# Hybrid decoder layer on eight cores: loads, history copies and RMS sums rearranged, and attention outputs transposed by DMA

### What does this kernel compute?

```python
z = x @ w_in + b_in
xr, gate, q, k, v = split(z)
xc = causal_conv(concat([conv_hist, xr]), conv_w, conv_b)   # width 4: 3 columns of history
lru_out, lru_last = rg_lru(xc, ...)                        # h = a*h + u along the sequence
y_lru = gelu(gate) * lru_out
y_attn = swa_banded(rope(q), rope(k), v, sinks)            # window 128
mixed = concat([rms_norm(y_lru, g_lru), rms_norm(y_attn, g_attn)])
h1 = layer_norm(ALPHA * x + mixed @ w_out + b_out)
hid = silu(h1 @ w_gate) * (h1 @ w_up)
h2 = layer_norm(ALPHA * h1 + hid @ w_down)
```

### Which lines change?

1. The row of biases and norm weights (`vrow`, 3.2 MB broadcast) is loaded after the second x tile, the sample's states after the first weights; SyncE waits for those. The two cache copies (`ks`, `vs`) are issued before the first FFN weights, not between those of the FFN.
2. The conv's three history columns are kept in two alternating buffers, written by ScalarE from PSUM and copied by ScalarE; VectorE's two small copies per chunk go. In the front, the scans of two chunks stand side by side, and their carries behind both.
3. The sum of squares of the recurrent output: VectorE adds the four squares, and TensorE sums the result over partitions once per tile, late (step 17), in place of four times.
4. The attention output's PV matmuls begin with `start` and no zero matmul.
5. Main tiles after the first: the normalised attention output goes to `mixT` by four DMA transposes on SyncE's queue, between the weight loads of the down stage, in place of 16 TensorE transposes and four ScalarE copies.
6. At the front's end, GELU of tile 8 comes earlier and the first projection of tile 9 is moved ahead of tile 8's transposes.

```diff
+SQ_ADD = (9, 16, 16)
+SUMS = 17
@@ sum_sq (TensorE)
-            for s in range(nsub):
-                m = pe.matmul(ssq_ps(T)[:, 2 * s:2 * s + 2], sl.y1[:, s * nt:(s + 1) * nt], ones_f[:, 0:2],
-                              start=False, stop=False)
+                pe.wait_ge(*l_v[T, 3, "QA"])
+                for s in range(nsub):
+                    m = pe.matmul(ssq_ps(T)[:, 2 * s:2 * s + 2], gates[0][:, s * nt:(s + 1) * nt], ones_f[:, 0:2], start=True, stop=True)
@@ att_pv
-                pe.matmul(ob[:, 0:260], zero_b[:, 0:128], zero_b[:, 0:260], start=True, stop=False)
...
-                              start=False, stop=ib == 1 and g == 3)
+                              start=ib == 0 and g == 0, stop=ib == 1 and g == 3)
@@ mix (TensorE)
-                if k == SQS[c]:
-                    sum_sq(n, c)
...
+            if k == SUMS:
+                sum_sq(n)
@@ front (TensorE), at its end
+            pe.wait_ge(*xt_lane(M0 + 1)[M0 + 1])
+            for c in range(4):
+                pe.wait_ge(*(l_a[M0, c, "GE"] if c < 2 else l_a[M0, 3, "TI"]))
+                proj_fm(M0 + 1, c, c * 128, xr_ps(M0 + 1, c), "XR")
             pe.wait_ge(*a_v[M0, 3, 1, "SCL"])
@@ FFN loop (TensorE)
-                    if 11 <= i < 15:
-                        mix_transposes(n, i - 11)
@@ xr_evac (ScalarE)
+                    ac.copy(sl.xe[:, 0:3], hist[:, (T - 1) % 2, c, :]).then_inc(*l_a.tick(T, c, "HX"))
+                ac.activation(hist[:, T % 2, c, :], xr_ps(T, c)[:, 509:512], AF.Identity, bias=fm(C_BXR + c)).then_inc(*l_a.tick(T, c, "HS"))
@@ conv (VectorE)
-                ve.tensor_copy(sl.xe[:, 0:hw], ht).then_inc(*l_v.tick(T, c, "HX"))
...
-            ve.tensor_copy(ht, sl.xe[:, ncol:ncol + hw]).then_inc(*(s_v.tick(c, "HS") if T == SMP else l_v.tick(T, c, "HS")))
@@ VectorE
+        def sq_add(T, c):
+
+            ve.wait_ge(*l_a[T, c, "YQ"])
+            if c > 1:
+                ve.wait_ge(*l_v[T, c - 1, "QA"])
+            ve.tensor_tensor(gates[0], gates[0], sq_of(T, c), ALU.add).then_inc(*l_v.tick(T, c, "QA"))
@@ SyncE
-        sp.dma_start(out=xh[0:NS, 1, 0, :], in_=xs).then_inc(*d_xs.tick(SMP))
...
+        sp.wait_ge(*c_wxr[1].all())
...
+        sp.wait_ge(*xt_lane(1)[1])
         sp.dma_start(out=vrow[:], in_=vrow_d[0].partition_broadcast(128)).then_inc(*c_vrow.tick())
...
+        sp.dma_start(out=ks[:, 0:124, :], in_=ck[:, 4:128, :]).then_inc(*d_out.tick("ksc"))
+        sp.dma_start(out=vs[:, 0:124, :], in_=cv[:, 4:128, :]).then_inc(*d_out.tick("vsc"))
         sp.wait_ge(*l_p[M0, "SSQ"])
...
             for i in range(4, NF):
                 dn_load(T, i)
+                if i == 14 and n < TEND:
+                    for s in range(4):
+                        sp.wait_ge(*a_v[n, s, "YN"])
+                        sp.dma_start_transpose(out=mixT[:, 4:8, s * 128:(s + 1) * 128], in_=yn[:, s, :]).then_inc(*d_mt[s].tick(n))
```

More of the change, by code:

```diff
@@ L64 @@
 MIXL = (7, 8, 15, 16)
-SQS = (8, 9, 16, 17)
+SQ_ADD = (9, 16, 16)
+SUMS = 17
 LN2_STAT = (2, 2, 3, 4)
@@ L184, in emit @@
     vaug = sb("vaug", [128, 5, 2, 65], BF16)
-    hist = sb("hist", [128, 4, 3])
+    hist = sb("hist", [128, 2, 4, 3])
     hcar = sb("hcar", [128, 4])
@@ L249, in slot_of, with sq_of @@
         return (smp_slot if T == SMP else main_slot if T > M0 else pre_slot)[c]
+    def sq_of(T, c):
+        return gates[c] if c < 2 and T != SMP else slot_of(T, c).y1
     def yat_of(n, s):
@@ L288, in emit @@
     d_he = lane("d_he", 16)
+    d_mt = [lane("d_mt%d" % s, 16) for s in range(4)]
     i_v = lane("init_dve")
@@ L387, in lru_gates, with sum_sq @@
             pe.matmul(i_ps(T, c), wxb_sb[:, c, :], sl.xb, start=True, stop=True).then_inc(*l_p.tick(T, c, "I"))
[L389 to L393, removed]
+        def sum_sq(T):
             _, nsub, nt = n_of(T)
-            sl = slot_of(T, c)
-            pe.wait_ge(*l_a[T, c, "YQ"])
-            for s in range(nsub):
-                m = pe.matmul(ssq_ps(T)[:, 2 * s:2 * s + 2], sl.y1[:, s * nt:(s + 1) * nt], ones_f[:, 0:2],
-                              start=False, stop=False)
[L400 to L404, removed]
+            if T == SMP:
+                for c in range(4):
+                    pe.wait_ge(*l_a[T, c, "YQ"])
+                    m = pe.matmul(ssq_ps(T)[:, 0:2], slot_of(T, c).y1, ones_f[:, 0:2], start=c == 0, stop=c == 3)
+            else:
+                pe.wait_ge(*l_v[T, 3, "QA"])
+                for s in range(nsub):
+                    m = pe.matmul(ssq_ps(T)[:, 2 * s:2 * s + 2], gates[0][:, s * nt:(s + 1) * nt], ones_f[:, 0:2], start=True, stop=True)
+            m.then_inc(*l_p.tick(T, "SSQ"))
         def qkv_proj(T, s, q):
@@ L493, in side @@
                 pe.wait_ge(*q_a[NT_PRE - 1, 3, "KTC"])
[L494 to L497, removed]
+                sum_sq(T)
                 pe.wait_ge(*l_a[T, 3, "TI"])
@@ L565, in front @@
                     side(4 * u + h)
+                    if u + 1 == NU:
+                        pe.wait_ge(*l_a[M0, 2 + h, "XE"])
+                        proj_fm(M0, h, 512 + h * 128, gt_ps(M0, h), "GT")
                 for h in range(2):
@@ L568, in front @@
                         front_xr((u + 1) // 2, 2 * ((u + 1) % 2) + h)
[L569 to L574, removed]
+                if u + 2 == NU:
+                    for c in (2, 3):
+                        pe.wait_ge(*a_a[M0, 12 + c, "EXP"])
                         proj_fm(M0, c, 512 + c * 128, gt_ps(M0, c), "GT")
@@ L579, in front @@
             lru_gates(M0, 3)
+            pe.wait_ge(*xt_lane(M0 + 1)[M0 + 1])
+            for c in range(4):
+                pe.wait_ge(*(l_a[M0, c, "GE"] if c < 2 else l_a[M0, 3, "TI"]))
+                proj_fm(M0 + 1, c, c * 128, xr_ps(M0 + 1, c), "XR")
             pe.wait_ge(*a_v[M0, 3, 1, "SCL"])
[L581 to L584, removed]
+            sum_sq(M0)
+            pe.wait_ge(*l_a[M0 + 1, 0, "XE"])
+            proj_fm(M0 + 1, 0, 512, gt_ps(M0 + 1, 0), "GT")
             for s in range(4):
@@ L630, in mix @@
                 pe.wait_ge(*q_a[n, 3, "KTC"])
-                ssq_open(n)
             for c in range(4):
-                if k == SQS[c]:
-                    sum_sq(n, c)
                 if k == GATE[c]:
                     lru_gates(n, c)
-            if k == SQS[3]:
-                ssq_close(n)
+            if k == SUMS:
+                sum_sq(n)
             if ATT_AT <= k < ATT_AT + 8:
@@ L715, in out_proj @@
             for s in range(nsub):
-                pe.wait_ge(*a_a[n, nsub - 1 if s == 0 else s, "MTC"])
+                if n > M0:
+                    pe.wait_ge(*d_mt[s][n])
+                else:
+                    pe.wait_ge(*a_a[n, nsub - 1 if s == 0 else s, "MTC"])
                 for dh in range(2):
@@ L743, in proj @@
         def proj(n, before):
-            pe.wait_ge(*xt_lane(n)[n])
-            for c in range(4):
-                if before > M0:
+            if before > M0:
+                pe.wait_ge(*xt_lane(n)[n])
+                for c in range(4):
                     pe.wait_ge(*f_v[before - 1, 1, c, "DN"])
[L749 to L752, removed]
+                    proj_fm(n, c, c * 128, xr_ps(n, c), "XR")
             for dh in range(2):
@@ L758, in proj @@
             for c in range(4):
-                pe.wait_ge(*l_a[n, c, "XE"])
-                proj_fm(n, c, 512 + c * 128, gt_ps(n, c), "GT")
+                if before > M0 or c:
+                    pe.wait_ge(*l_a[n, c, "XE"])
+                    proj_fm(n, c, 512 + c * 128, gt_ps(n, c), "GT")
             for s in range(2):
@@ L800, in pe_program @@
         for c in range(4):
-            m = pe.transpose(ps[0][0:3, c * 128:(c + 1) * 128], hist[:, c, :], ident_f[:, :])
+            m = pe.transpose(ps[0][0:3, c * 128:(c + 1) * 128], hist[:, (TEND - 1) % 2, c, :], ident_f[:, :])
         m.then_inc(*s_p.tick("CP"))
@@ L809, in xr_evac @@
         def xr_evac(T, c):
-            ac.wait_ge(*l_p[T, c, "XR"])
+            sl = slot_of(T, c)
+            ac.wait_ge(*l_p[T, 3 if T == SMP else c, "XR"])
             if T > 0:
                 ac.wait_ge(*l_v[T - 1, c, "U1"])
-            elif T == SMP:
-                ac.wait_ge(*l_p[T, 3, "XR"])
-            ac.activation(slot_of(T, c).xc, xr_ps(T, c), AF.Identity, bias=fm(C_BXR + c)).then_inc(*l_a.tick(T, c, "XE"))
+                ac.wait_ge(*l_a[T - 1, c, "HS"])
+            elif T == 0:
+                ac.wait_ge(*i_v["kz"])
+            if T != SMP:
+                if T == M0:
+                    ac.wait_ge(*c_flag.all())
+                    ac.activation(sl.xe[:, 0:3], hist[:, (T - 1) % 2, c, :], AF.Identity, scale=flag[:, 0:1]).then_inc(*l_a.tick(T, c, "HX"))
+                else:
+                    ac.copy(sl.xe[:, 0:3], hist[:, (T - 1) % 2, c, :]).then_inc(*l_a.tick(T, c, "HX"))
+                ac.activation(hist[:, T % 2, c, :], xr_ps(T, c)[:, 509:512], AF.Identity, bias=fm(C_BXR + c)).then_inc(*l_a.tick(T, c, "HS"))
```

(78 more changed lines are left out.)

### What did one profiled run look like?

How to read it: one execution, slowest core, us unless ns; L and a number is a source line. 1 busy time by engine, 2 the same in 40 slices (tenths; PEclk the granted TensorE clock), 3 DMA queues, 4 the chain that set the end, 5 groups by cost and what they waited for, 6 DMA issues and landing times.

```text
span 1917.1 us, 27993 instructions; the slowest of 8 cores (1904.2 to 1917.1 us)
## 1 busy us (share of the span) xinstructions
PE 1588.2 (83%) x8430; PEld 738.9 (39%) x8430; DVE 1336.1 (70%) x2545; ACT 768.6 (40%) x1280; POOL 118.5 (6%) x82
## 2 busy tenths in 40 slices
PE   2546564479799989988998899899989999996994
PEld 0212221144344444443444345444534444443531
DVE  1887898767665886588568847883887388746525
ACT  1776766735322542254234423541453155313100
POOL 2200002000100010001000100020002000100000
PEclk9766676679899999999999999999999999997997
DMA  9997971263533254335423542355144614531532
GB/s 173 148 130 100 117 96 49 25 113 92 175 120 91 82 186 138 73 92 189 137 60 104 197 131 47 115 187 144 46 128 163 170 33 136 176 113 58 177 94 82
DMA packets 92986, 224.54 MB, mean 117 GB/s; under 512 B 16708, under 2 KB 36292, under 8 KB 92104
## 3 DMA queue, kind: packets, MB, share of 16 engines
q1 hardware_dynamic: 63272, 180.82, 30.2%
q0 software_dynamic: 29568, 41.93, 17.7%
HBM read 246.88 MB, written 37.10 MB: 148 GB/s over the span
## 4 chain that ended last, share of the span: by engine, by line
PE 54%; DVE 23%; issue 13%; ACT 6%; DMA 3%; DVEq 1%; ACTq 0%; POOL 0%; SPq 0%; POOLq 0%
PE ps L704 16%; PE ps L666 10%; PE ps L681 9%; PE ps L722 5%; DVE lt L1108 4%; PE ps L376 4%; DVE bnst L1410 2%; DVE lt L1156 2%; PE ps L412 2%; DVE hs_sb L1108 2%; PE ps L599 2%; DMA w_in_sb<-w_in 2%; DVE xh L1108 2%; DVE wgu L1108 2%; PE ps L398 1%
## 5 line engine op out<-in xcount | busy, mean ns | idle before, releaser
L666 PE MATMUL ps<-h1T,wgu 128*128 128x512 bf16 x1408 | 354.7, 394 | 27.8 <-DVE hs_sb L1108 17.4
L681 PE MATMUL ps<-h1T,wgu 128*128 128x512 bf16 x1408 | 343.1, 384 | 0.0
L704 PE MATMUL ps<-wdn,hidT 128*128 128x512 bf16 x1408 | 318.0, 379 | 0.0
L666 PEld LDWEIGHTS ps<-h1T,wgu 128*128 128x128 bf16 x1408 | 135.5, 101 | 199.8 <-issue 71.5
L681 PEld LDWEIGHTS ps<-h1T,wgu 128*128 128x128 bf16 x1408 | 140.0, 99 | 171.2 <-issue 13.3
L704 PEld LDWEIGHTS ps<-wdn,hidT 128*128 128x128 bf16 x1408 | 132.0, 98 | 159.2 <-issue 14.7
L998 ACT ACTIVATE hs_sb<-ps 128x512 f32<-128x512 f32 x176 | 104.3, 593 | 200.5 <-PE ps L666 136.8
L1108 DVE SCALAR_TENSOR_TENSOR xh<-xh,st,vrow_sb 128x1024 f32<-128x1024 f32 (+1 forms) x132 | 168.7, 1283 | 7.6 <-DVE st L1432 0.5
L1108 DVE SCALAR_TENSOR_TENSOR hs_sb<-hs_sb,ps 128x512 f32<-128x512 f32 x176 | 120.2, 683 | 76.0 <-ACT hs_sb L998 60.0
L1108 DVE SCALAR_TENSOR_TENSOR xh<-xh,ps 128x512 f32<-128x512 f32 (+1 forms) x66 | 40.9, 681 | 171.1 <-PE ps L704 123.0
L1108 DVE SCALAR_TENSOR_TENSOR hidT<-hs_sb,ps 128x512 bf16<-128x512 f32 x176 | 120.9, 687 | 38.5 <-DVE hs_sb L1108 19.8
(11 more groups left out here) (234 smaller groups left out, 2145.4 us busy)
## 6 DMA issues: line engine op xcount, KB each, us to landing
wgu<-wgu_b SPq DMA_DIRECT2D x176, 512.0 KB, 4.0
wdn<-wdn_b SPq DMA_DIRECT2D x176, 256.0 KB, 2.7
xh<-xmain SPq DMA_DIRECT2D x32, 512.0 KB, 5.4
yp<-xh SPq DMA_DIRECT2D x32, 512.0 KB, 5.8
wgu_b<-w_gu POOLq DMA_DIRECT2D x6, 1536.0 KB, 35.6
xh<-xpreT POOLq DMA_DIRECT2D x8, 1024.0 KB, 25.4
hidT<-xmainT POOLq DMA_DIRECT2D x8, 1024.0 KB, 14.0
vrow_sb<-vrow SPq DMA_DIRECT2D x1, 3204.0 KB, 19.8
```

Of the source, the lines that this page charges most:

```text
L666: m = pe.matmul(bG[:, :], wgu[:, sl, 0, k, :], h1T[:, k, :], start=k == 0, stop=k == 7)
L681: m = pe.matmul(bU[:, :], wgu[:, sl, 1, k, :], h1T[:, k, :], start=k == 0, stop=k == 7)
L704: m = pe.matmul(ps[s][:, :], hidT[:, f, s * 128:(s + 1) * 128], wdn[:, i % 4, f2, :], start=f == 0, stop=f == NF - 1)
```

### How fast was the old version?

| | |
|---|---|
| median of 3 runs | 1919.71 us |
| profiled execution | 1918.62 us, span of its slowest core (core 1) 1917.1 us |
| TensorE busy | 1588.2 us, 83% |
| VectorE busy | 1336.1 us, 70% |
| ScalarE busy | 768.6 us, 40% |
| TensorE, 120 to 360 us (front) | 127.7 of 240 us, granted clock 0.67 to 0.68 |
| VectorE, 120 to 360 us (front) | 199.1 of 240 us |
| TensorE, 1060 to 1540 us (three of the 160 us stretches) | 150.8 to 152.8 of 160 us |
| VectorE, 1060 to 1540 us | 112.5 to 113.3 of 160 us |
| span of the cores | 1904.2 to 1917.1 us |

### Did it help?

Change in run time: -0.75%.

The changed kernel took 1906.42 us (median of 5 runs, 1901.43 to 1911.32) against 1919.71 us before: a ratio of 0.9925, 95% interval 0.9898 to 0.9952. In some executions one die runs at a lower granted clock and the time is longer; every ratio here leaves those out. The profiled execution took 1901.43 us; its slowest core, core 4, spans 1899.5 us.

A forecast was written before the change was run, and what follows sets the result against it. The prediction took the front as held first by a load, then by VectorE, and the main tiles by TensorE. Front 34 plus main tiles 30 less 6 for DMA transposes made 58 us saved: 1862 us, range 1825 to 1905.

The forecast's parts named there:

- 34 us in the front: Front: first load about 9 us, history copies 11, paired scans 3, reordered end 6, cache copies 5; together 34 us.
- 30 us in the main tiles: Main tiles: 10 us from waits for squares, some 20 from f32 sums, zero matmuls and transposes removed; together 30 us.
- 6 us lost to the DMA transposes: Main tiles' down stage: weight loads queue behind the DMA transposes, costing 6 us.
- so I count 10: Main tiles: of TensorE's 39.3 us waiting for squares, 10 us saved by one late sum, as VectorE is itself behind.
- The slower case that the prediction named: Down stage: transposes at 8.3 us each cost 26 us per tile, near 2040 us; slower by over 0.2%: chance 0.09.
- the cache copies: Tile 8's FFN: copies taken from between the weights save most of one 8.7 us wait, say 5 us.
- The initial load: Front: bias row moved behind the second x tile gives back about 9 of the first projection's 31.9 us wait.
- VectorE's saved copies: Front: history copies moved to ScalarE, about 18 us over 36 chunks, counted as 11 since VectorE also waits for ScalarE.
- the paired scans: Front: pairing the scans gives perhaps 3 us.
- The matmuls taken away: Main tiles: three quarters of f32 sums, zero matmuls and transposes, about 50 us busy, some 20 as real time.

### Why was the prediction wrong?

1862 us were predicted, from 34 us in the front, 30 us in the main tiles and 6 us lost to the DMA transposes. The time was 1906.4 us.

**The main cause of the small gain is where the one RMS sum stands in TensorE's stream.** It was put at the head of gate/up step 17, right behind VectorE's last two adds. TensorE works in order, so the gate matmuls, whose last operand was ready 3.9 us earlier (1054.46 against 1058.36 us in tile 11), waited behind it; 29.6 us in seven waits are booked at the sum. With the same work, and only the sum (and the 0.15 us VectorE step that reads it) one step later, the kernel took 1872.2 us in place of 1906.4 us, ratio to the kernel before 0.9744 in place of 0.9925. Not all of the 29.6 us came back: TensorE's waits for SiLU grew from 44.4 to 57.4 us, so these waits fell by 16.6 us. The rest of the 34 us I put down to the granted clock, which went with them: time at half clock fell from 12.0 to 6.3 us per tile, and steps 15 to 17 of the tile shown went from 22.5 us at a clock of 0.85 to 17.6 us at 1.00.

**The step that failed: of TensorE's 39.3 us of waits for squares, "the sum is now late and once ... so I count 10" as won.** A wait was taken as partly gone because there were fewer of them. The 39.3 us are of the whole span; in the main tiles 34.0 us in 17 waits became 29.6 us in seven. The chain behind the last sum (scan, product, square) was unchanged, and two adds, 1.48 us, were put at its end, just ahead of the point at which TensorE needs it. And where a sum did go, in steps 8 and 9, nothing was won: TensorE waits 1.8 us per tile for SiLU there, where it had waited 1.7 us for squares. In steps 16 and 17 it now waits 2.5 us for SiLU and then 4.2 us for the sum, 6.7 us where it was 3.4 for both. The prediction did name VectorE as being behind in these steps, and counted only 10 of the 39 us for that reason. Measured, the waits for squares and for SiLU together rose from 51.4 (34.0 and 17.4) to 74.0 us (29.6 and 44.4): 22.6 us more in place of 10 less. That the merged sum could lengthen the waits was not among its terms.

**The 6 us for the DMA transposes: right mechanism, wrong size.** Weight loads do queue behind them. With the transposes back on TensorE alone the kernel took 1885.0 us, 21 us less than changed; on top of the later sum it is 17 us. Four issues of 1.2 us hold the queue for 5.1 us while TensorE uses up a weight block per 1.73 us. An estimate from these rows: 5.2 us until the next block is issued and 2.9 us until it lands make 8.1 us, against 6.9 us for the four blocks loaded ahead, so 1.2 us of waiting per tile; the waits were 1.4 to 2.5 us, 15.0 us in all. The prediction had no price for an issue. With the same transposes issued from ScalarE's queue 14 us came back. The slower case that the prediction named, 8.3 us for each transpose, did not occur: each landed 2.3 us after its issue (median).

**The front: slightly more than counted.** 34 us were counted, 5 of them for the cache copies. The first FFN matmul came 34.4 us earlier, and tile 8's FFN, where the copies had stood, gave 6.1 us more; its 8.7 us wait for FFN weights is gone. The initial load, counted as 9 us, gave 10.3. Part of the lead was lost again at a later load, as TensorE waited 17.8 us for further input weights: the first scans end 13.5 us earlier than before, the fifth 8.0, the last 35.2 (medians of the cores). That VectorE's saved copies and the paired scans earned the rest, chunk by chunk, fits these times, but no run took the parts of the front one by one.

**The matmuls taken away: less than counted, as far as it shows, and visible only once the two faults are mended.** With the sum one step later and TensorE's transposes the six later periods take 1093.9 us against 1111.2 before, 17 us less, where the 30 us counted for seven tiles come to 26 for six. That version keeps TensorE's transposes, so what they would have given is not in it. The kernel took 1855.2 us, 7 us below the prediction, since the front and tile 8's FFN gave 49 us there. With the four sums and TensorE's transposes both put back, so that of the main tiles' part only the PV matmuls without zero matmuls and the histories on ScalarE stay, the six periods take 1102.3 us, 9 us less than before.

What is not settled: how much of the 34 us is the wait itself and how much the clock. No run held the clock fixed.

### What carries over to other kernels?

When an instruction that waits for a slow engine is moved or merged in an in-order stream, look at what stands behind it, not at how many such waits there are: put it behind work that is already ready, as the same sum one step later shows (34 us). Ask also which wait comes next: a wait that is taken away can come back as a wait for another engine, as here for SiLU. A DMA issue takes time on the queue that issues it; put the costly ones on a queue that feeds nobody at that moment, and compare their issue time, and the landing of the load behind them, with the prefetch depth. When a change in several parts gives less than its sum, cut the trace by stage first: here it showed at once that one stage had given all it should and another had lost.

### What did the runs show of the hardware?

Issuing a DMA transpose of 128 x 512 bf16 took 1.19 to 2.33 us on SyncE (median 1.22) and 1.21 to 1.36 us on ScalarE, against 0.32 us (median) for a plain weight load. The 128 KB landed 2.3 us after issue from SyncE's queue (median), where a plain load of 128 KB took 2.0 us and a plain 256 KB block 2.9 us; from ScalarE's queue, beside SyncE's weight loads, it took 5.4 us. The Trainium skill, page "Advanced Engine Details and Errata", section "X-Bar Transpose (TRN2)", says that such transposes are as fast as regular DMAs. For the landing from SyncE's queue this trace about agrees (2.3 against 2.0 us), for the issue it does not (1.22 against 0.32 us), and the issue is what cost time here.

The clock fell to 1.2 GHz after waits of about 3 us at step 16 and at the sum in the changed kernel (2.95 and 3.05 us, then 0.50 and 0.56 granted). With the later sum TensorE stood 2.83 us before gate matmul 17 of the same tile, and the clock stayed at 1.00: there a wait of nearly that length was not followed by a fall.

VectorE's product of two tiles takes longer on average in the third and fourth chunk of a main tile than in the first two. VectorE's groups of the changed kernel, whole span:

```profile
L1180 DVE TENSOR_TENSOR lt<-pg_sb,lt 128x512 f32<-128x512 f32 x14 | 20.7, 1476 | 0.0
L1180 DVE TENSOR_TENSOR lt<-gg_sb,lt 128x512 f32<-128x512 f32 x16 | 11.0, 691 | 0.0
```

Of the 14, six took 2.47 to 2.76 us, and each of them ran beside one of GpSimd's residual adds (2.6 us each on average); the other eight took 0.69 us. The Trainium skill, page "SBUF — State Buffer", section "SBUF: two separate sides", describes a port pair shared by VectorE and GpSimd that one instruction, of VectorE with two inputs in SBUF or of GpSimd, holds to its end. The trace agrees in that the product at 1045.03 us took 2.76 us and ended 0.55 us after GpSimd's add (1044.91 to 1047.24 us). The kernel before has the same (1359 and 692 ns), and the faster kernel with the sum one step later has seven slow ones of 14, so it does not explain the difference; no run here took it away.
